# Weight units stored as four contiguous column blocks and loaded in pieces of 2 KB

## What was changed

The host stores each unit as four blocks one after the other, each 128 partitions by 512 f32 in one contiguous 256 KB. In the kernel a whole unit is still one load into the same buffer layout, but its source now gives each partition four pieces of 2 KB, 256 KB apart. Loads of parts now read one contiguous block. The four parts of x become a tensor of their own: the first in blocks like a unit, the others as contiguous 1 MB.

```diff
--- before.py
+++ after.py
@@ -469,6 +469,10 @@
 
         block = ctx.enter_context(nc.Block())
 
+        def one_block(unit, b):
+
+            return unit.rearrange("p c -> (p c)").rearrange("(b p c) -> b p c", b=NB, p=P)[b, :, :]
+
         @block.sync
         def _(sp_):
             sp_.dma_start(pos_t[:, 0:P].bitcast(I32), pos).then_inc(pos_in, 16)
@@ -500,15 +504,15 @@
 
                     for b in range(NB):
                         cols = slice(BW * b, BW * (b + 1))
-                        sp_.dma_start(raw[RAW_SLOT[ARRIVAL_OF["x_in", 0]]][:, cols], xT[:, b, :]).then_inc(x_part_in[b], 16)
-                        sp_.dma_start(dst[:, cols], w[i, :, cols]).then_inc(part_in[0][b], 16)
+                        sp_.dma_start(raw[RAW_SLOT[ARRIVAL_OF["x_in", 0]]][:, cols], one_block(xT[0, :, :], b))\
+                            .then_inc(x_part_in[b], 16)
+                        sp_.dma_start(dst[:, cols], one_block(w[i, :, :], b)).then_inc(part_in[0][b], 16)
                 elif kind == "unit" and i in IN_PARTS:
                     for b in range(NB):
                         cols = slice(BW * b, BW * (b + 1))
-                        sp_.dma_start(dst[:, cols], w[i, :, cols]).then_inc(part_in[IN_PARTS.index(i)][b], 16)
+                        sp_.dma_start(dst[:, cols], one_block(w[i, :, :], b)).then_inc(part_in[IN_PARTS.index(i)][b], 16)
                 elif kind == "x_in":
-                    sp_.dma_start(dst[:].rearrange("p (k s) -> p k s", k=UK), xT[:, UK * i:UK * (i + 1), :])\
-                        .then_inc(raw_in[RAW_SLOT[n]], 16)
+                    sp_.dma_start(dst[:], xT[i, :, :]).then_inc(raw_in[RAW_SLOT[n]], 16)
                 elif kind == "mem_rows_in":
                     sp_.dma_start(dst[:], memRows[i, :, :]).then_inc(raw_in[RAW_SLOT[n]], 16)
                 elif kind == "mem_in":
@@ -516,7 +520,8 @@
                     sp_.dma_start(dst[:].rearrange("p (k s) -> p k s", k=KT // 2), memT[:, half, :])\
                         .then_inc(raw_in[RAW_SLOT[n]], 16)
                 else:
-                    sp_.dma_start(dst[:], w[i, :, :]).then_inc(raw_in[RAW_SLOT[n]], 16)
+                    blocks = w[i, :, :].rearrange("p c -> (p c)").rearrange("(b p c) -> p b c", b=NB, p=P)
+                    sp_.dma_start(dst[:].rearrange("p (b c) -> p b c", b=NB), blocks).then_inc(raw_in[RAW_SLOT[n]], 16)
                 if (kind, i) == ("unit", 10):
 
                     sp_.wait_ge(ang_ready, 1)
@@ -1438,7 +1443,19 @@
             units[i] = blocks[kind, n // UK][n % UK]
         else:
             units[i] = blocks[kind][n]
+        units[i] = by_blocks(units[i])
     return units
+
+
+def by_blocks(unit):
+
+    return np.ascontiguousarray(unit.reshape(P, NB, BW).transpose(1, 0, 2)).reshape(P, NB * BW)
+
+
+def x_parts(x_t):
+
+    parts = [x_t[:, UK * i:UK * (i + 1), :].reshape(P, UK * S) for i in range(X_PARTS)]
+    return np.stack([by_blocks(parts[0]), *parts[1:]])
 
 
 def tiles(vector):
@@ -1475,7 +1492,7 @@
 
         seen = (slot[None, :] > np.arange(T)[:, None]) & (token >= 0)[None, :]
         own = {
-            "x_t": x_t,
+            "x_t": x_parts(x_t),
             "x_own": x_t[:, :, :T],
             "pos": np.broadcast_to(a["positions"][0].astype(np.int32)[token[:P] % S], (P, P)),
             "sb_bias": np.tile(np.where(seen, 0.0, NEG).astype(np.float32), (2, 1)),
```

## What the kernel has to compute

```python
h = rmsnorm(x, norm_mix_g)
q_a, k_a, v_a, q_b, k_b, v_b = jnp.split(h @ w_in, IN_SPLITS, axis=-1)
o_a = swa_sink_attention(rope(q_a), rope(k_a), v_a, sinks)
o_b = stick_breaking_attention(q_b, k_b, v_b)
gates = jax.nn.sigmoid(h @ w_gate + b_gate).reshape(B, S, 2, D)
x = x + (gates[:, :, 0] * (o_a @ w_branch_a) + gates[:, :, 1] * (o_b @ w_branch_b)) @ w_out
x = x + memory_cross_attention(rmsnorm(x, norm_cross_g), rmsnorm(mem, norm_mem_g), w_xq, w_xkv, w_xo)
x = x + swiglu(rmsnorm(x, norm_ffn_g), w_gu, w_down)
return rmsnorm(x, final_norm_g)
```

## The kernel as it stood

| | |
|---|---|
| time, median | 894.06 us |
| lowest time | 892.48 us |
| profiled execution's own time | 893.17 us |
| its span, slowest core | 891.4 us (all cores 884.9 to 891.4) |
| busy PE / DVE / ACT | 764.2 / 702.7 / 595.2 us |
| DMA moved | 270.52 MB, mean 303 GB/s |
| weight loads | 241 of 1,024 KB, 28 of 256 KB |

### One profiled run, no edit

The page is one execution under the profiler, slowest core; times in us unless marked ns, Lnnn a source line. Parts: engine busy times, 40 slices in busy tenths (PEclk is TensorE's granted clock), DMA queues, the critical chain, the costliest instruction groups (busy, mean ns, idle before and its releaser), DMA issues.

```text
span 891.4 us, 8793 instructions; the slowest of 8 cores (884.9 to 891.4 us)
## 1 busy us (share of the span) xinstructions
PE 764.2 (86%) x3372; PEld 606.4 (68%) x3372; DVE 702.7 (79%) x534; ACT 595.2 (67%) x508; POOL 64.8 (7%) x62
## 2 busy tenths in 40 slices
PE   5999998999999977999988788888777877777676
PEld 4877887878888866788867567776555655555444
DVE  3997768778777878998866899977777787777776
ACT  5846664666666569887657778766666667666574
POOL 3630002000000000003012300000000000000000
PEclk9999999999999998999998999979999999899998
DMA  8968997898777789999999999999999999999993
GB/s 249 330 213 260 273 293 242 256 301 272 253 245 255 255 279 340 344 339 329 338 338 334 346 347 329 343 333 347 338 345 336 341 343 332 340 339 345 334 261 103
DMA packets 41802, 270.52 MB, mean 303 GB/s; under 512 B 4896, under 2 KB 5664, under 8 KB 10016
## 3 DMA queue, kind: packets, MB, share of 16 engines
q1 hardware_dynamic: 41472, 269.90, 91.0%
q10 hardware_dynamic: 288, 0.06, 0.0%
HBM read 269.42 MB, written 0.52 MB: 303 GB/s over the span
## 4 chain that ended last, share of the span: by engine, by line
PE 46%; DMA 27%; DVE 15%; ACT 8%; issue 3%; SPq 1%; ACTq 0%; DVEq 0%
DMA raw<-w_stream 25%; PE light_ps L1268 11%; PE light_ps L1269 11%; DVE w_lo L876 10%; ACT w_hi L618 5%; PE heavy_ps L1197 3%; PE heavy_ps L1198 3%; PE heavy_ps L1199 3%; PE heavy_ps L1180 2%; PE heavy_ps L1182 2%; PE heavy_ps L1181 2%; PE after_ps L1290 2%; DMA raw<-x_t 1%; PE heavy_ps L1213 1%; PE heavy_ps L1215 1%
## 5 line engine op out<-in xcount | busy, mean ns | idle before, releaser
L876 DVE TENSOR_TENSOR w_lo<-raw,w_hi 128x2048 fp32r<-128x2048 f32 (+1 forms) x230 | 493.2, 2162 | 131.2 <-ACT w_hi L618 130.5
L618 ACT ACTIVATE w_hi<-raw 128x2048 fp32r<-128x2048 f32 (+1 forms) x230 | 404.5, 1776 | 150.4 <-DMA raw<-w_stream 73.5
L1268 PE MATMUL light_ps<-w_hi,act 128*128 128x512 f32 x328 | 140.4, 428 | 40.1 <-DVE w_lo L876 37.8
L1269 PE MATMUL light_ps<-w_lo,act 128*128 128x512 f32 x416 | 170.7, 410 | 0.0
L1268 PEld LDWEIGHTS light_ps<-w_hi,act 128*128 128x128 f32 x328 | 65.4, 200 | 66.4 <-DVE w_lo L876 53.8
L1269 PEld LDWEIGHTS light_ps<-w_lo,act 128*128 128x128 f32 x416 | 83.2, 200 | 15.9
L876 DVE TENSOR_TENSOR w_lo<-raw,late_hi 128x2048 fp32r<-128x2048 f32 (+1 forms) x39 | 83.0, 2135 | 10.4 <-ACT late_hi L618 10.4
L1268 PE MATMUL light_ps<-w_hi,hidden 128*128 128x512 f32 x140 | 61.1, 436 | 28.2 <-DVE w_lo L876 28.1
L618 ACT ACTIVATE late_hi<-raw 128x2048 fp32r<-128x2048 f32 (+1 forms) x39 | 69.3, 1778 | 14.1 <-DMA raw<-w_stream 13.1
L1269 PE MATMUL light_ps<-w_lo,h 128*128 128x512 f32 x192 | 74.9, 390 | 0.0
L1268 PE MATMUL light_ps<-w_hi,h 128*128 128x512 f32 x192 | 74.8, 389 | 0.0
(11 more groups left out here) (222 smaller groups left out, 979.7 us busy)
## 6 DMA issues: line engine op xcount, KB each, us to landing
raw<-w_stream SPq DMA_DIRECT2D x241, 1024.0 KB, 20.7
raw<-w_stream SPq DMA_DIRECT2D x28, 256.0 KB, 14.5
raw<-x_t SPq DMA_DIRECT2D x3, 1024.0 KB, 13.2
raw<-mem_rows SPq DMA_DIRECT2D x2, 1024.0 KB, 7.4
raw<-mem_t SPq DMA_DIRECT2D x2, 1024.0 KB, 19.0
raw<-x_t SPq DMA_DIRECT2D x4, 256.0 KB, 8.3
x<-x_own SPq DMA_DIRECT2D x1, 512.0 KB, 14.4
out_t<-t SPq DMA_DIRECT2D x4, 128.0 KB, 1.9
```

Source lines behind the costliest of these rows:

```text
L618: return nc.scalar.activation(dst, src, ACT.Copy, **kw)
L876: return nc.vector.tensor_tensor(dst, a, b, op)
L1268: mm(dst, tokens, hi, start=k == 0, stop=False)
L1269: last = mm(dst, tokens, lo, start=False, stop=k == end)
```

## Forecast, written ahead of the run

The prediction took the weight stream to bound the kernel from about 340 us on. Its 510 us would stay, and contiguous parts would gain 2 us at the end and 1 at the start: 891 us, range 872 to 935.

## On the chip

New time over old: 1.0421, so slower.

The changed kernel takes 930.57 us (median of 5 runs) beside 892.48 us of the kernel before in the same job: a ratio of 1.0421, with a 95% interval of 1.0403 to 1.0438. It is slower by 4.2%, about 38 us. Executions in which a die ran at a lower granted clock than the other are left out of comparisons, except on the chip that first ran the first two experiments, where TensorE's clock was low (about 0.9) on all cores with every kernel, so that its times are compared with each other alone.

What follows compares the result with a forecast made beforehand.

Steps and rivals of the forecast that it cites:

- Its point on what bounds the kernel: From about 340 us on, the weight stream bounds; over 510 us, one per cent of transfer rate is about 5 us.
- the one from the bursts to the stream: 2 KB parts at 360 to 395 GB/s near the end taken to show that packet length leaves the stream's 340 alone.
- Sum: the stream's 510 us stay.: Stream from about 340 us on: cutting 8 KB packets into 2 KB was claimed to leave its 510 us unchanged.
- The second term: Last four units, contiguous: 2.4 MB at 340 GB/s in 7.1 us, not 9.1, gaining 2 us; one more at the start.
- The rival that the prediction named: Short packets themselves cost: 266 GB/s throughout makes 510 us 652, the kernel about 1,035; slower by over 2% had chance 0.30.
- The prediction's remark that a quarter of that loss would give 930 us: A quarter of the loss from running the whole stream at 266 GB/s would already give 930 us.

Runs made afterwards that it cites:

- the first two experiments: On that chip: kernel before with whole units cut into 2 KB pieces, 962.80 to 967.38 us; changed kernel with whole units in 8 KB rows, 925.26 to 944.39.
- run 1: Not a run's label: the words are part of "had run 1,450 products", TensorE's count by 340 us before the change.

## Review

### Why the prediction was wrong

The prediction was 891 us, no change beside 892.48 us; the kernel took 930.57 us. Its point on what bounds the kernel held: the stream from 340 us on is limited by its transfers, and one per cent of their rate is worth about 5 us. The measured rate fell from 339 or 340 to between 312 and 317 GB/s, and the end moved by 38 us.

The step that failed is the one from the bursts to the stream. At the end of the kernel before, parts in 2 KB packets had moved 360 to 395 GB/s for 2 us. The prediction concluded that the engines carry short packets faster than 340, that the 340 is a limit of shared memory, and that packet length therefore leaves it alone: "Sum: the stream's 510 us stay." The first half is true: one core alone, with 2 KB packets, held 398 GB/s. The conclusion is not. It treats the two limits as one that hides the other, and so puts the short packets of the whole units at nothing. The runs show that neither limit hides the other: with eight cores loading, and nothing but loads, 8 KB packets moved 336 GB/s and 2 KB packets 313, although on one core alone they moved 422 and 398. In the block order of the change, short packets add 0.22 us to each unit of 1 MB with one core loading (387 GB/s) and with eight (314). What mattered was not whether 2 KB packets can run faster than 340, but whether they run slower than 8 KB packets in the same place; no 2 KB loads ran for long in the kernel before to be compared. The burst wasn't in the same place either: in its 2.1 us the seven other cores, each timed from its own start, moved 129 to 330 GB/s, where each had moved 337 to 340 in the stream.

The main cause is the shorter packet. With the whole units cut into 2 KB packets and the addresses left in the order of before, the kernel took 924.85 and 926.17 us beside 887.36 and 889.30 us of the kernel before on the same chip, 37 us more, where the change cost 38. With whole units put back to rows of 8 KB and all the rest of the change kept, it took 885.30 to 892.52 us: the loss is gone. The Trainium skill, page "Perfetto Trace Analysis", section "DMA Optimizations", says that making transfers larger, from 2 KB to 4 or 8 KB, can raise throughput much where a kernel is bound by DMA. The trace with nothing but loads on eight cores agrees in direction: at 1 MB for each load, packets of 2, 4 and 8 KB moved 313, 326 and 336 GB/s, a gain of 7%.

The second term, 2 us at the end and 1 at the start from contiguous parts, is not shown. The prediction read the 266 GB/s of the last four units, which are loaded in parts, as the price of taking 2 KB out of every 8 KB, and put contiguous parts at 340. The direction held: with contiguous parts and rows of 8 KB for the rest, these units moved 325 GB/s on the slowest core. But the 266 was the lowest of eight cores, whose mean was 301, and held 0.95 of 2.42 MB in 8 KB packets; the mean with contiguous parts was 328. The last transfer that the chain of waits goes back to was, with either, a whole unit and no part. The kernel with contiguous parts and rows of 8 KB took 885.30 to 892.52 us beside 887.36 and 889.30 us of the kernel before, so no gain can be told. Nor does one show at the start: by 340 us TensorE had run 1,450 products before the change and 1,448 after it.

The rival that the prediction named, that short packets themselves are slow, was the right one, but its full price was too high: it took the 266 GB/s of strided parts as the rate of all short packets and came to 1,035 us. The rate of 2 KB packets in the stream is about 316. The prediction's remark that a quarter of that loss would give 930 us hit the time by luck, as nothing in it said why a quarter.

Issue was not the main limit: with loads alone on eight cores, two queues in turn moved 314 or 315 GB/s in 2 KB packets on every core, and one queue 309 to 313. The Trainium skill, page "DMA: Bandwidth & Descriptors", section "Issuing engines are not separate DMA queues", says that issuing from several engines saves only the issuing time; the trace agrees within these few GB/s. In the changed kernel issuing did become slower (0.33 to 2.5 us for each load in the median), and about half as much was in flight. But with loads alone two queues had 9.8 MB underway in place of 5.6, and that brought back about 4 of the 28 GB/s that 2 KB packets lost.

Open: whether the cost arises on the reading or on the writing side of an engine, and why, with loads alone, 2 KB pieces in the order of addresses of before lose more on eight cores (0.23 us a unit) than on one (0.15), while the blocks of the change lose the same. Neither was tried apart.

### What to carry to other kernels

In a stretch bound by transfers, the length of the packet is a cost of its own, even where a limit shared by the cores lies below what short packets reach alone: read the rate of a size in the same stretch, or measure it with loads only, and do not infer it from a burst. Store what is loaded whole so that each partition gets one long row. Contiguous blocks are worth a thought only for loads that are cut up anyway; here they moved about 9% faster (328 beside 301 GB/s), and no gain in time could be told. A burst above a limit shows what an engine can do, not what a cost below the limit will add.

### What the runs showed that was not expected

The shorter packets halved what was underway. With 2 KB packets about 5.4 MB were in flight between 400 and 800 us in place of 10.7 MB, and the issue of a load took 2.5 us in the middle. On the slowest core there is also a pause in the transfers; the windows (stretch, length, busy time and instructions by engine, TensorE clock, DMA share, GB/s) show it at 480 us.

```profile
core 2: us, PE busy (x) PEld busy (x) DVE busy (x) ACT busy (x) POOL busy (x), PEclk, DMA share, GB/s
...
470.00:480.00 10.00, 7.62 (x28) 4.81 (x27) 5.27 (x4) 2.49 (x2) 0.00 (x0) 0.73 0.98 317
480.00:490.00 10.00, 8.53 (x41) 6.99 (x40) 2.98 (x5) 6.18 (x12) 0.00 (x0) 0.84 0.55 184
```

Between 480 and 490 us the DMA share fell to 0.55 and the rate to 184 GB/s, and then came back. In slices of 2 us the lowest rate was 57 GB/s on this core and 136 to 219 on the others. Between 455 and 500 us the queue waited for buffers, up to 10.3 us for one that a product of a heavy unit (one whose products are for all tokens) had to free (us in total, times, longest):

```profile
SPq L524 <- PE heavy_ps L1220: 11.8, 2, 10.3
```

The kernel before waits for the same product between 430 and 480 us, and longer:

```profile
SPq L519 <- PE heavy_ps L1215: 17.4, 2, 12.3
```

Yet on its slowest core, with twice as much underway, no slice of 2 us between 420 and 500 us fell below 266 GB/s. On another of its cores one slice, at 472 us, fell to 143, so the pause isn't new, but deeper. That less underway runs out sooner in such a wait fits both; no run changed it alone. On core 2 the dip is worth at most some 4 us (0.45 of 10 us).
